# Turning activation blocks with transposing DMAs instead of TensorE, with weight refills held meanwhile

**Profiler page.** The page is one execution under the profiler, slowest core; times in us unless marked ns, Lnnn a source line. Parts: engine busy times, 40 slices in busy tenths (PEclk is TensorE's granted clock), DMA queues, the critical chain, the costliest instruction groups (busy, mean ns, idle before and its releaser), DMA issues.

```text
span 1395.9 us, 19150 instructions; the slowest of 8 cores (1390.4 to 1395.9 us)
## 1 busy us (share of the span) xinstructions
PE 1321.1 (95%) x7030; PEld 668.8 (48%) x7118; DVE 525.3 (38%) x692; ACT 460.2 (33%) x911; POOL 95.2 (7%) x187
## 2 busy tenths in 40 slices
PE   6999999999989999999998999999898999999995
PEld 3566654445445666654443444444343444444442
DVE  2322222337577222212356311123366821122237
ACT  3311113344447211112267111133343731112236
POOL 2100000010001000000001000000100000000000
PEclk7999999999999999999999999999999999999998
DMA  9996321059054454230099964310884255432003
GB/s 216 179 245 121 66 46 31 1 88 186 9 99 71 81 90 79 46 61 1 10 229 220 231 125 73 64 31 0 144 136 75 49 98 92 88 53 54 1 15 121
DMA packets 34332, 126.54 MB, mean 91 GB/s; under 512 B 4416, under 2 KB 4672, under 8 KB 33600
## 3 DMA queue, kind: packets, MB, share of 16 engines
q0 software_dynamic: 25296, 90.25, 39.1%
q1 hardware_dynamic: 8944, 35.05, 7.5%
HBM read 206.03 MB, written 9.51 MB: 154 GB/s over the span
## 4 chain that ended last, share of the span: by engine, by line
PE 83%; ACT 5%; DVE 5%; DMA 4%; issue 3%; POOL 0%; ACTq 0%; DVEq 0%; POOLq 0%; SPq 0%
PE ps L218 55%; PE ps L554 23%; PE ps L543 3%; ACT big L223 2%; DMA y<-big 2%; DVE nT L227 2%; DVE big L231 1%; PE ps L321 1%; DMA h<-xT 1%; DVE zsc L227 1%; DVE big L227 1%; ACT L223 1%; DMA ring<-w 1%; ACT sg L223 1%; ACT nT L223 1%
## 5 line engine op out<-in xcount | busy, mean ns | idle before, releaser
L218 PE MATMUL ps<-nT,ring 128*128 128x384 bf16 (+1 forms) x4125 | 785.0, 351 | 22.7 <-DVE nT L227 8.4
L218 PEld LDWEIGHTS ps<-nT,ring 128*128 128x128 bf16 x4160 | 409.6, 99 | 393.7 <-issue 47.2
L231 DVE TENSOR_TENSOR big<-ps,sg 128x384 bf16<-128x384 f32 (+1 forms) x220 | 133.9, 610 | 489.7 <-PE ps L218 476.4
L223 ACT ACTIVATE sg<-ps 128x384 f32<-128x384 f32 (+1 forms) x237 | 127.0, 537 | 500.0 <-PE ps L218 490.3
L554 PE MATMUL ps<-ring,big 128*128 128x512 bf16 x1291 | 285.3, 379 | 6.3 <-DVE big L231 4.9
L554 PEld LDWEIGHTS ps<-ring,big 128*128 128x128 bf16 x1320 | 127.9, 98 | 155.8 <-issue 6.1
L259 POOL DMA_DIRECT2D ring<-w x170 | 90.3, 536 | 1225.6 <-PE ps L218 657.7
L223 ACT ACTIVATE big<-ps 128x1024 bf16<-128x1024 f32 (+4 forms) x88 | 75.6, 870 | 227.9 <-PE ps L554 193.1
L227 DVE SCALAR_TENSOR_TENSOR zsc<-ps,st,gains 128x1024 f32<-128x1024 f32 x51 | 65.4, 1283 | 206.4 <-ACT st L223 206.1
L554 PE MATMUL ps<-ring,nT 128*128 128x512 bf16 x468 | 105.4, 379 | 3.0 <-DVE big L231 2.4
L231 DVE TENSOR_TENSOR big<-ps,big 128x384 f32<-128x384 f32 (+3 forms) x77 | 50.7, 686 | 62.5 <-PE ps L218 44.6
(11 more groups left out here) (69 smaller groups left out, 429.6 us busy)
## 6 DMA issues: line engine op xcount, KB each, us to landing
ring<-w POOLq DMA_DIRECT2D x170, 512.0 KB, 9.2
h<-x SPq DMA_DIRECT2D x17, 512.0 KB, 25.9
y<-big SPq DMA_DIRECT2D x13, 512.0 KB, 10.1
gains<-gain SPq DMA_DIRECT2D x12, 512.0 KB, 12.6
h<-xT SPq DMA_DIRECT2D x3, 1536.0 KB, 12.9
big<-xT SPq DMA_DIRECT2D x2, 2048.0 KB, 18.5
y<-zsc SPq DMA_DIRECT2D x4, 512.0 KB, 8.4
big<-pT POOLq DMA_DIRECT2D x2, 512.0 KB, 10.6
```

The costliest lines, as they stand in the source:

```text
L218: ins = nc.tensor.matmul(out_ap, l, r, start=(i == 0), stop=(i == n - 1))
L223: return ACT.mark(nc.scalar.activation(**kw))
L231: return DVE.mark(nc.vector.tensor_tensor(out=out, in0=in0, in1=in1, op=op))
```

**Old kernel.**

| | before |
|---|---|
| time, median of 3 | 1397.19 us |
| the profiled execution's own time | 1397.02 us |
| its span, slowest core | 1395.9 us |
| TensorE matmul busy | 1321.1 us (95%) |
| VectorE busy | 525.3 us (38%) |
| ScalarE busy | 460.2 us (33%) |
| chain that ended last | PE 83%, ACT 5%, DVE 5%, DMA 4%, issue 3% |
| q0 (GpSimd's queue) | 90.25 MB, 39.1% of 16 engines |
| q1 (SyncE's queue) | 35.05 MB, 7.5% |
| TensorE transposes | 408, 30.4 us busy (overlapping their neighbours) |

**Task.**

```python
h = x + 0.5 * rmsnorm(swiglu(rmsnorm(x, ffn1_pre_g), w_gate, w_up, w_down), ffn1_post_g)
n = rmsnorm(h, mix_pre_g)
proj = n @ w_in                       # b_a | c_a | h_a | u | v, 512 columns each
y_a = b_a * causal_dwconv3(c_a * h_a)
y_b = u * (tril(w_s) @ rmsnorm(v) + b_s)          # chunks of 128 positions
h = h + rmsnorm(concat(rmsnorm(y_a), rmsnorm(y_b)) @ w_out, mix_post_g)
h = h + 0.5 * rmsnorm(swiglu(rmsnorm(h, ffn2_pre_g), w_gate, w_up, w_down), ffn2_post_g)
h = h + rmsnorm(sigmoid(h @ ple_w_gate) * (p @ ple_w_proj), ple_post_g)
```

**Patch.** The identity, the queue of blocks to turn and every TensorE transpose with its PSUM bank and ScalarE copy are gone. Each block is now written in one of two buffers of its own (`nbr`) and turned by one DMA with transpose from SyncE's queue straight into `nT`; each of these waits for the one before. Refills of slots freed in the last block of a `tok_stage` (and from the last tile of the mixer on) are held until the last block of that stage is turned. The next pass's inputs (`xt_load`) also wait for that.

```diff
@@ -155,7 +155,7 @@
     gain_t = nc.alloc_sbuf_tensor("gains", [128, 3, D], F32)
     zsc_t = nc.alloc_sbuf_tensor("zsc", [128, 2, D], F32)
     sg_t = nc.alloc_sbuf_tensor("sg", [128, 2, 512], F32)
-    ident_t = nc.alloc_sbuf_tensor("ident", [128, 128], BF16)
+    nbr_t = nc.alloc_sbuf_tensor("nbr", [128, 2, 8, 128], BF16)
     ones_t = nc.alloc_sbuf_tensor("ones", [128, 128], BF16)
     wmT_t = nc.alloc_sbuf_tensor("wmT", [128, 8, 128], BF16)
     wmTs_t = nc.alloc_sbuf_tensor("wmTs", [128, 8, 128], BF16)
@@ -165,7 +165,7 @@
     sv_t = nc.alloc_sbuf_tensor("sv", [128, 4, 3, 8], F32)
     carry_t = nc.alloc_sbuf_tensor("carry", [128, 4, 2], F32)
     sct_t = nc.alloc_sbuf_tensor("sct", [128, 4, 32], F32)
-    ncv_t = nc.alloc_sbuf_tensor("ncv", [128, 4, 32], F32)
+    ncv_t = sct_t
 
     bigf = big_t[:].bitcast(F32)
     hmid = big_t[:, 0:NFF * WMAX].rearrange("p (j s) -> p j s", j=NFF)
@@ -260,9 +260,12 @@
         fill_ev[f] = ev
         wr["issued"] += 1
 
-    def pay_owed(wait):
+    def hold_fills(n=0):
+        wr["limit"] = wr["issued"] + n
+
+    def pay_owed(wait, limit=2 * NFILL):
         POOL.wait(wait)
-        wr["limit"] = 2 * NFILL
+        wr["limit"] = limit
         n, wr["owed"] = wr["owed"], 0
         for _ in range(n):
             issue_next()
@@ -305,29 +308,21 @@
         e3 = act([e2], out=s[:, 2:3], in_=s[:, 1:2], func=AF.Exp, scale=-0.5)
         return s[:, 2:3], e3
 
-    tq = []
     nT_ev = {}
-
-    def queue_T(b, src, wait):
-        tq.append((b, src, wait))
-
-    def emit_T(bank_of, on_act=True):
-        b, src, wait = tq.pop(0)
-        bank = bank_of()
-        o = bank.t.bitcast(BF16).rearrange("p (k s) -> p k s", k=8)
-        PE.wait(wait, ev_ident)
-        ins = None
-        for k in range(8):
-            ins = nc.tensor.transpose(o[:, k, :], src[:, k, :], ident_t[:])
-        ev = PE.mark(ins)
-        dst = nT_t[:, :, b * 128:(b + 1) * 128]
-        if on_act:
-            e = act([ev], out=dst, in_=o, func=AF.Copy)
-        else:
-            e = copy_v([ev], dst, o)
-        bank.free = e
-        nT_ev[b] = e
-        return ev
+    t_sem = [DmaSem(nc, "t%d" % i) for i in range(2)]
+    t_ev = [None, None]
+    t_n = {"i": 0}
+
+    def turn_buffer():
+        i = t_n["i"] % 2
+        return nbr_t[:, i, :, :], t_ev[i]
+
+    def turn(b, src, wait):
+        i = t_n["i"] % 2
+        t_n["i"] += 1
+        SP.wait(wait, t_ev[1 - i])
+        nT_ev[b] = t_ev[i] = t_sem[i].add(
+            nc.sync.dma_start(out=nT_t[:, :, b * 128:(b + 1) * 128], in_=src, transpose=True))
 
     h_ev = {}
 
...
@@ -460,15 +450,9 @@
         nt = len(P.tiles)
         for s, ti in order or [(s, ti) for ti in range(nt) for s in range(heads)]:
             f, fev = hd[s]
-            while tq and any(b not in nT_ev for b in P.blocks(ti)):
-                emit_T(get_bank)
-            if s == heads - 1 and ti + 1 < nt:
-                while tq and tq[0][0] in P.blocks(ti + 1):
-                    emit_T(get_bank)
             evl = gu_unit(P, f, fev, 2 * s, ti, guard, hooks.get((s, ti)))
             if ti == nt - 1:
                 release(f, evl)
-        assert not tq
         for s in range(heads, NFF // 2):
             f, fev = next_fill()
             for ti in range(nt):
@@ -563,8 +547,6 @@
             if hooks and b in hooks:
                 hooks[b]()
             st = post_stat(b, pair, ev, c, j0)
-            while tq and tq[0][0] <= b - lag:
-                emit_T(get_tp)
             e = post_apply(b, pair, st, gpost)
             if lag == 1:
                 pre_fn(b, ev)
@@ -646,16 +628,13 @@
                 zev.append(e)
             if ti == nt - 1:
                 release(fH, evl)
-            if ti == 0:
-                while tq:
-                    ev_T = emit_T(get_bank)
             if ti + 1 < nt:
                 ev_zi2 = copy_v([zev[3], conv_ev.get(ti - 1)], zt[(ti + 1) % 2][:, :, 0:2], z[:, :, wp:wp + 2])
             else:
                 e_carry = copy_v([zev[3]], carry_t[:], z[:, :, wp:wp + 2])
             ce = []
             for c in range(4):
-                e = act([zev[c], ev_zi, ev_T], out=yab[:, c, c0:c0 + wp], in_=z[:, c, 2:2 + wp], func=AF.Copy,
+                e = act([zev[c], ev_zi], out=yab[:, c, c0:c0 + wp], in_=z[:, c, 2:2 + wp], func=AF.Copy,
                         scale=gcol(CW + 8 + c))
                 if smp:
                     e = act(None, out=yab[:, c, c0 + wp:c0 + w].rearrange("p (q s) -> p q s", q=16),
...
@@ -791,6 +770,7 @@
                 b.free = e
                 sqa.append(square(y, w, e))
             if ti == nt - 1:
+                hold_fills()
                 release(fB, evl)
             for c in range(4):
                 bank = get_bank()
@@ -843,13 +823,14 @@
         h_free.clear()
         gate_ev = {}
         xs = {}
-        ev_T = None
+        if N is not None:
+            xt_load(N, 0, [nT_ev[P.nb - 1]])
+            xt_load(N, 1)
+            pay_owed([nT_ev[P.nb - 1]], NFILL + 3)
         for gi, grp in enumerate(groups):
             lastg = gi == len(groups) - 1
             sig = {}
             for b in grp:
-                while tq and b not in nT_ev:
-                    ev_T = emit_T(get_tp)
                 pair, ev = proj_block(P, b, 8, lambda k, b=b: nT_t[:, k, b * 128:(b + 1) * 128], 4, fg, [nT_ev[b]],
                                       lastg and b == grp[-1])
                 gate_ev[b] = ev
@@ -859,13 +840,7 @@
                 e = act([ev, gb_guard(b)], out=gb(b), in_=pt[:], func=AF.Sigmoid)
                 lo.free = hi.free = e
                 sig[b] = e
-                if gi == 0 and b == grp[-1]:
-                    while tq:
-                        ev_T = emit_T(get_tp)
                 del nT_ev[b]
-            if N is not None and gi == 0:
-                xt_load(N, 0, [ev_T])
-                xt_load(N, 1)
             zev = {}
             for b in grp:
                 pair = get_pair()
@@ -952,17 +927,19 @@
         else:
             gu_stage(P, 3, guard1, {(0, 0): (1, next_mid)})
         xn_ev.clear()
-        def pre_mid(gi, j0):
+        def pre_mid(gi):
             def f(b, ev_d):
-                e = pre(b, gi, nb(b, j0), ev_d)
-                queue_T(b, nb(b, j0), e)
-                last_pre["ev"] = e
+                dst, ev_t = turn_buffer()
+                last_pre["ev"] = e = pre(b, gi, dst, [ev_d, ev_t])
+                turn(b, dst, e)
             return f
 
         last_pre = {"ev": None}
         nT_ev.clear()
+        hold_fills()
         tok_stage(P, NFF, 6, lambda b, k: hmid[:, k, b * 128:(b + 1) * 128], lambda b: [hm["ev"]],
-                  base + G1POST, 4.0, 1, 14, pre_mid(base + GMPRE, 14))
+                  base + G1POST, 4.0, 1, 14, pre_mid(base + GMPRE))
+        pay_owed([nT_ev[P.nb - 1]])
         gain_load(base + G2PRE, [last_pre["ev"]])
         gain_load(base + G2POST, [last_pre["ev"]])
 
@@ -970,7 +947,7 @@
         ACT.wait(vo_last)
         nT_ev.clear()
         tok_stage(P, 8, 2, lambda b, k: nT_t[:, k, b * 128:(b + 1) * 128], lambda b: [norm_ev[b]],
-                  base + GMPOST, 1.0, 3, 0, pre_mid(base + G2PRE, 0), {0: tail})
+                  base + GMPOST, 1.0, 3, 0, pre_mid(base + G2PRE), {0: tail})
         gain_load(base + GPLE, [last_pre["ev"]])
         gain_load(base + NGAIN + G1POST, [last_pre["ev"]])
 
@@ -980,13 +957,13 @@
         for i, r0 in enumerate(sorted(set([P.rows[0]] + ([P.rows[8]] if P.nb == 9 else [])))):
             n = 1024 if i == 0 else 128
             pT_ev = pt_sem.add(nc.gpsimd.dma_start(out=pT_v[:, :, i * 1024:i * 1024 + n], in_=pT_d[:, :, r0:r0 + n]))
+        pay_owed([nT_ev[P.nb - 1]])
         gu_stage(P, 3, guard_none)
-        if N is not None:
-            wr["limit"] = NFILL + 3
+        hold_fills(1)
 
         def cast(b, ev_d):
-            e = copy_v([h_ev[b], ev_d], nb(b, 14), h_t[:, b, :].rearrange("p (k s) -> p k s", k=8))
-            queue_T(b, nb(b, 14), e)
+            dst, ev_t = turn_buffer()
+            turn(b, dst, copy_v([h_ev[b], ev_t], dst, h_t[:, b, :].rearrange("p (k s) -> p k s", k=8)))
 
         nT_ev.clear()
         tok_stage(P, NFF, 6, lambda b, k: hmid[:, k, b * 128:(b + 1) * 128], lambda b: [hm["ev"]],
```

More of the change, by code:

```diff
@@ L352, in build_program @@
     mbd_v = bigf[:, CB + 1216:CB + 1344]
-    identf = bigf[:, CB + 1344:CB + 1472]
     h_sem = [DmaSem(nc, "h%d" % b) for b in range(9)]
@@ L377, in build_program @@
     ev_ones = pchain(nc.gpsimd.memset(ones_t[:], 1.0 / 512.0))
-    pchain(nc.gpsimd.memset(identf, 0.0))
-    ev_if = pchain(nc.gpsimd.affine_select(out=identf, in_=identf, compare_op=ALU.not_equal, fill=1.0, base=0,
-                                           pattern=[[-1, 128]], channel_multiplier=1))
     pchain(nc.gpsimd.memset(mask_v, 1.0))
@@ L396, in build_program @@
         xt_load(PASSES[0], ti, [fill_ev[ti - 1][0]])
-    ev_ident = copy_v([ev_if], ident_t[:], identf)
```

(2 more changed lines are left out.)

**Outcome.** New time over old: 0.9856, so faster.

The changed kernel took 1377.82 us, the median of 4 runs (1376.33 to 1379.56), beside 1397.19 us for the kernel before: a ratio of 0.9856, 95% interval 0.9832 to 0.9879. That is 20 us. In some executions of every kernel the cores of one die are granted a lower clock and take longer; every time of a kernel from here on is the median without these.

What follows compares the result with a forecast made beforehand. The prediction took TensorE (95% busy) to bound the kernel. Saving 15 us in the down projections and 3 us in the output projection, together 18 us, less 1 us for held refills, gave 1380 us, range 1370 to 1412.

Steps and rivals of the forecast that it cites:

- The main term: Down and output projections: 408 transposes removed, 51 blocks of 0.45 us, 23 us of TensorE, of which 18 us comes back.
- the loss by the holds: Held refills start some 10 us later but are needed 30 us or more after the stage: 1 us, most at pass boundary.
- the down projections 15 us: In the 34 blocks of the down projections the whole transpose time comes back, 15 us.
- the step that failed: Output projection, 17 blocks: VectorE and ScalarE are close behind TensorE, so only 3 us of 7.6 counts as saved.
- The length of a turn: Each 256 KB turning transfer takes 5 us; down projections keep up, output projection falls about 1 us a block behind, covered.
- The way to slower: Turns of 10 us or more delay output and down projections: 50 us of waits less 18, about 1430 us; chance 0.25.

**Why the prediction was right.**

The prediction was 1380 us, 18 us saved and 1 us lost; measured were 1377.8 us and 20 us. The main term, TensorE's time for the transposes, is shown. That the total came within 3 us is in part luck: the loss by the holds was 12 us larger than counted, a gain of 10 us was not counted at all, and the transposes brought 5 us more than counted.

**The main cause: TensorE no longer does the transposes.** I took 0.45 us for each of 51 blocks, 23 us in all, from the distance between the first transpose and the next matmul, and counted 18 us of them as saved. With the 408 transposes put back in the changed kernel, into banks that nobody reads, it took 1400.3 us: 23 us more, and no faster than the kernel before. The chain of work that ended last is TensorE's for 83% of the span, so its own time counts nearly in full. Putting them back also changed the order of the PSUM banks: TensorE's wait for a bank in the second pass fell from 6.6 to 0.5 us at one seam and came up from nothing to 3.7 us at another (core 0). So the 23 us are not the transposes' own time to the last microsecond.

**Where it was saved.** I gave the down projections 15 us, the output projection 3 us. On core 0, from the start of each down projection to the start of the next stage, the four down projections saved 20.1 us. Beyond the transposes of their blocks the seams behind the first of each pass came free: before, the mixer's first matmul waited 2.6 us for ScalarE's copy of a turned block in the first pass and 3.5 us for a bank in the second; afterwards it waited for nothing. Around the second of these waits TensorE's granted clock had been 0.78 and 0.88 in 20 us, against 1.00 after the change (full clock is its level of 2.4 GHz); that is a part of the 6.6 us by which the second mixer became shorter. Two waits of TensorE in it went as well, 1.3 us for ScalarE's copy of the last turned block and 1.2 us for VectorE at its end.

**The output projection: the step that failed.** Of the 7.6 us of transposes in its 17 blocks I had counted 3 us as saved, because VectorE and ScalarE are close behind. In the stage itself nothing was saved: 3.6 us gained in the first pass, 3.8 us lost in the second (core 0). The gate/up stage behind it gave 0.5 and 2.2 us more; before the change it held the transposes of the last blocks, and in the second pass a wait of 2.1 us for ScalarE's copy. So both stages together saved 2.5 us, near my 3 us, but not for my reason: the first pass gave back all of its 9 transposes (4.1 us of 4.1), the second lost 1.6 us. I had not seen that the transposes also took part in the rotation of the PSUM banks. Without them the next stage in the second pass begins with a bank of the last block and waits 6.6 us for VectorE; TensorE's granted clock was 0.75 and 0.91 in the two 10 us stretches around it, a mixture of its levels of 2.4 and 1.2 GHz. With the stage made to begin with the pair used longest ago, and nothing else changed, the kernel took 1368.8 us, 9 us less.

**The length of a turn.** My estimate of 5 us was too long: 3.1 us in the median, 1.2 us of it on SyncE's queue before the next instruction. At that it fits even the output projection's 3.45 us a block, and TensorE never waited for one. With the turning DMAs left out altogether the kernel took 1375.3 us, so that all they cost is about 2.5 us, if anything. The Trainium skill, "DMA: Bandwidth & Descriptors", section "Latency and other measured facts", states 261 GB/s for a transposing DMA, measured on one kernel with a non-contiguous middle dimension; at that rate 256 KB would move in about 1 us, as an estimate from this figure. The 3.1 us here are for issue, transfer and completion together, and no run separates them.

**The holds: the size was off, and so was my idea of their part.** I counted 1 us for later refills, because a fill landed in about 9 us and was needed 30 us or more after the stage. Added alone to the kernel before, the holds cost 13 us (1410.6 us), 10 to 11 us of it at the pass boundary, and a fill then took 13.8 us in the median: the refills are pushed into the time in which the next inputs and the results are moved, the DMA engines are full there (busy share 1.00 to 1.05), ScalarE may write its next result into a buffer only when the store from this buffer has landed, and TensorE's embedding projection waits for ScalarE, 8.6 to 10.6 us on all cores. On the slowest core of the changed kernel it reads so (timeline of ScalarE, then granted clock and busy times):

```profile
726.22 1.02 ACT L223 ACTIVATE big<-ps 128x1024 f32<-128x1024 f32 x1
729.99 1.02 ACT L223 ACTIVATE big<-ps 128x1024 f32<-128x1024 f32 x1 [2.75 <-DMA y<-big]
735.06 1.02 ACT L223 ACTIVATE big<-ps 128x1024 f32<-128x1024 f32 x1 [4.04 <-DMA y<-big]
```

```profile
720.00:730.00 10.00, 5.87 (x23) 2.06 (x21) 5.18 (x5) 3.60 (x7) 1.06 (x2) 0.83 1.00 212
730.00:740.00 10.00, 3.73 (x8) 0.87 (x8) 3.61 (x4) 5.78 (x9) 1.05 (x2) 0.50 1.03 218
740.00:750.00 10.00, 9.19 (x26) 2.86 (x27) 9.79 (x13) 3.88 (x10) 1.05 (x2) 0.65 1.05 209
750.00:760.00 10.00, 8.88 (x39) 3.45 (x38) 2.92 (x3) 7.77 (x9) 1.87 (x4) 1.00 1.02 209
```

The last three figures of each row are the granted clock, the DMA share and GB/s. ScalarE waits for stores of results, TensorE is busy 3.7 of 10 us, its clock goes down to 0.50 (1.2 GHz) and is back at 1.00 only after 750 us. The waits and the clock together make the way from the last part to the second tile of the next pass 69.1 us long on this core, against 60.9 us on core 0, which waited 2.0 us.

**What was left out of the sum.** I gave the 51 ScalarE copies no price of their own. The kernel with the holds alone took 1410.6 us; the one with the turning DMAs and holds but with the transposes still on TensorE took 1400.3 us. So 10 us come from what else differs between these two: the copies are off ScalarE and out of the waits, the next inputs are loaded at the last turn instead of after the first group of the last part, and the blocks have buffers of their own; these were not run apart. So the way from the kernel before goes 13 us up by the holds, 10 us down by the copies and the earlier load, 23 us down by TensorE, 20 us net. These are steps in one order; in another order they can have other sizes, as the holds show next.

**The way to slower, averted.** I had named turns of 10 us and more, and about 1430 us for them. Without the holds, the turns as they are, that time was measured: the last turns of a stage landed up to 29.9 us after issue, TensorE waited 37.7 us for them in three places, and the kernel took 1433.7 us. It came another way than I had said: the median turn stayed at 3.1 us, and the long waits, 16.1 and 21.2 us, were behind the first down projection of each pass, not in the output projection. The Trainium skill, "DMA: Bandwidth & Descriptors", section "Issuing engines are not separate DMA queues", states that transfers issued by different engines run on the same 16 DMA engines and interleave; the trace agrees, a turn takes 3.1 us alone and up to 29.9 us among the fills of another engine's queue. So neither part of the change is good alone: the holds alone lose 13 us, the turning DMAs alone some 37 us, both together gain 20 us.

**What to carry to other kernels.**

Work taken off the engine that bounds the kernel was worth about its issue distance times its count here, and a DMA can take it over if its latency among the other traffic of that moment, not its median, is below the distance between blocks. Keep bulk refills out of the way of a short transfer that the next stage waits for, and look then at where the deferred refills land. When instructions that took part in a rotation of buffers are removed, look at each seam again: here the bank with which one stage begins was worth 9 us.

**What the runs showed of the hardware.**

- A DMA with transpose of 128x1024 bf16 from SBUF to SBUF took 1.22 us on SyncE's queue and 3.0 to 3.1 us to land in the median; with refills in flight single ones took 24.66 and 29.9 us. The 51 of them raised the page's count of packets under 512 B from 4,416 to 58,272.
- A wait of TensorE cost it clock as well: around 6.6 us of idle time the granted clock was 0.75 and 0.91 in two stretches of 10 us; with TensorE busy 3.7 of 10 us it was 0.50 (1.2 GHz).
- With one hold undone four cores, two in each die, were granted 0.81 to 0.83 for some 160 us, which lies between the two levels, and took 1402.8 to 1404.8 us where the others took 1374.1 to 1376.4 us. Their program and the wait of 6.6 us before it were the same; what sets it off was not found.
- With the refills held back, a weight fill of 512 KB took 13.8 us in the median to land with the holds alone and 14.5 us with the turns as well, against 9.2 us without holds, with the turns or without.
